# Visiting the attention tiles of a hybrid decoder step from both ends of the width range

### Which function is being tuned?

```python
score = jnp.where(kpos[None, :] <= qpos[:, None], score, -jnp.inf)
_, idx = lax.top_k(score, topk)
...
logits = jnp.einsum('btngd,btknd->btngk', qg, k_sel) * (HEAD_DIM ** -0.5)
logits = logits + rel_bias[t5_bucket(qpos - idx)]
p = jax.nn.softmax(jnp.where(valid, logits, -jnp.inf), axis=-1)
o = jnp.einsum('btngk,btknd->btngd', p, v_sel)
```

### What was edited?

The order of the tiles was 16, 15, 14, ..., 1, 0. It becomes 16, 15, 0, 14, 1, 13, 2, 12, 3, 11, 4, 10, 5, 9, 6, 8, 7. Tiles 0 and 1 load no mask, so the count that a mask load is waited for with is worked out from the new order. The step numbers of the convolution and of its LayerNorm stay as they are.

```diff
-TILE_ORDER = [LAST] + list(range(LAST - 1, -1, -1))
+TILE_ORDER = [LAST] + [x for i in range(LAST // 2) for x in (LAST - 1 - i, i)]
...
-        masks_loaded = lambda n: 16 * (n // 2 + (1 if n % 2 else NH))
+        masks_loaded = lambda n: 16 * (sum(1 for m in range(n % 2, n + 1, 2) if TILE_ORDER[m] >= 2) + (0 if n % 2 else NH - 1))
```

### What does the profiler show before the change?

How to read it: one execution, slowest core, us unless ns; L and a number is a source line. 1 busy time by engine, 2 the same in 40 slices (tenths; PEclk the granted TensorE clock), 3 DMA queues, 4 the chain that set the end, 5 groups by cost and what they waited for, 6 DMA issues and landing times. The chain is left out here.

```text
span 1676.4 us, 27980 instructions
## 1 busy us (share of the span) xinstructions
PE 1498.1 (89%) x10518; PEld 1275.7 (76%) x10518; DVE 1011.1 (60%) x2123; ACT 696.3 (42%) x1238; POOL 417.8 (25%) x270
## 2 busy tenths in 40 slices
PE   5788988998998969999799999999999988469998
PEld 5686888987998949999766777776666766358886
DVE  3342898888998979888724344445565754334222
ACT  3344512234112263232126555556566656354331
POOL 2111223441123912322131011011223323043220
PEclk9999998999999999999979999999999999789999
DMA  7742265220338522224391315401112122395542
GB/s 236 221 113 51 47 105 124 74 76 25 93 98 284 127 83 64 76 56 121 119 223 48 65 53 116 103 14 35 40 46 88 56 72 78 91 213 164 176 151 94
DMA packets 183354, 172.69 MB, mean 103 GB/s; under 512 B 58956, under 2 KB 155348, under 8 KB 182700
## 3 DMA queue, kind: packets, MB, share of 16 engines
q1 hardware_dynamic: 176572, 152.91, 34.3%
q10 hardware_dynamic: 6136, 16.95, 3.4%
q0 software_dynamic: 512, 1.05, 0.2%
HBM read 109.35 MB, written 58.19 MB: 100 GB/s over the span
## 5 line engine op out<-in xcount | busy, mean ns | idle before, releaser
L845 PE MATMUL psum<-xh,wh 128*128 128x384 f32 (+1 forms) x1040 | 347.2, 334 | 20.3 <-ACT hst L782 10.8
L845 PE MATMUL psum<-xh,wl 128*128 128x384 f32 (+1 forms) x1040 | 343.7, 330 | 0.0
L845 PE MATMUL psum<-xl,wh 128*128 128x384 f32 (+1 forms) x1040 | 343.5, 330 | 0.0
L1436 ACT ACTIVATE pts<-psT 128x512 f32<-128x512 f32 (+1 forms) x302 | 167.1, 572 | 250.9 <-PE psT L1717 228.8
L1606 DVE CUSTOM_DVE_ANT_0 L<-psU,mask 128x512 f32<-128x512 f32 (+3 forms) x260 | 143.3, 593 | 129.7 <-PE psU L1711 125.3
L845 PEld LDWEIGHTS psum<-xh,wh 128*128 128x128 f32 x1040 | 199.3, 192 | 23.3 <-ACT hst L782 13.6
L1733 PE MATMUL psO<-pts,vs 128*64 128x128 f32 x2176 | 181.2, 287 | 27.4 <-ACT pts L1436 27.4
L845 PEld LDWEIGHTS psum<-xl,wh 128*128 128x128 f32 x1040 | 199.3, 192 | 0.0
L845 PEld LDWEIGHTS psum<-xh,wl 128*128 128x128 f32 x1040 | 198.9, 191 | 0.0
L995 DVE TENSOR_SCALAR_CACHE_REDUCE hit<-scores,T 128x1792 bf16<-128x1792 f32 (+8 forms) x120 | 184.6, 1539 | 11.7 <-issue 0.9
L693 POOL TENSOR_TENSOR wl<-uw,wh 128x1024 fp32r<-128x1024 f32 x44 | 121.5, 2762 | 277.0 <-ACT wh L730 277.0
(11 more groups left out here) (269 smaller groups left out, 2473.8 us busy)
## 6 DMA issues: line engine op xcount, KB each, us to landing
uw<-in_w_in SPq DMA_DIRECT2D x28, 512.0 KB
uw<-in_w_in SPq DMA_DIRECT2D x32, 256.0 KB
qt<-d_q SPq DMA_DIRECT2D x16, 512.0 KB, 4.0
xst<-in_x_prompt SPq DMA_DIRECT2D x15, 512.0 KB, 4.2
xr<-in_x_prompt SPq DMA_DIRECT2D x15, 512.0 KB, 4.4
out_y_prompt<-fin SPq DMA_DIRECT2D x15, 512.0 KB, 3.0
gate<-d_ga SPq DMA_DIRECT2D x17, 256.0 KB, 4.5
d_mix<-mix SPq DMA_DIRECT2D x17, 256.0 KB, 2.2
```

The costliest lines, as they stand in the source:

```text
L845: last = nc.tensor.matmul(u[:, 0:k * P], a[:, w % 2, cc, :], x[:, s0:s0 + k, cc, :], start=(cc == 0 and e == 0), stop=(cc == KC - 1 and e ...
L1436: A.activation(out, src, ACT.Copy).then_inc(act_pt, 1)
```

### What were the times without the change?

| | us |
|---|---|
| median of 3 runs | 1675.13 |
| range of the runs | 1675.01 to 1680.53 |
| profiled execution, its own time | 1678.09 |
| profiled execution, span of the trace | 1676.4 |
| TensorE busy | 1498.1 (89%) |
| VectorE busy | 1011.1 (60%) |
| ScalarE busy | 696.3 (42%) |
| GpSimd busy | 417.8 (25%) |

### What was expected?

TensorE was taken to bound the attention stage while tiles are wide, and to starve in the narrow tail. The terms 24 + 5 + 10 - 8 gave 31 us slower: 1704 us, range 1681 to 1722.

### Did it help?

The edit cost 3.4% of the run time.

The changed kernel took 1733.07 us (median, 1730.27 to 1738.89) against 1675.07 (1674.67 to 1680.53): a ratio of 1.0343 with an interval of 1.0306 to 1.038, so 58 us slower. The profiled execution took 1730.63 us, its span is 1729.0; the profile of the kernel before is of an execution of 1678.09 us, so the two traces lie 52.5 us apart and not 58.

What follows compares the result with a forecast made beforehand.

Steps and rivals of the forecast that it cites:

- the convolution's windows: Convolution quarters 1 and 3, on tiles 0 and 1: TensorE waits about 12 us for window loads, twice, 24 us.
- the clock: Attention and convolution stage, behind the two waits for windows: some 5 us lost to a lower TensorE clock.
- late bias bands: Behind narrow tiles 2, 3 and 4: waits of about 6, 4 and 2 us, less some LayerNorm work, 10 us.
- the 8 us given back: Narrow tail of attention: about 8 us regained, for tile changes between narrow tiles and for the clock.
- The other side: Wide work fills the tail's gaps and windows land in time: some 15 us back, 1660 us; faster by over 0.5%: 0.07.

### Why was the prediction wrong?

The direction and the main mechanism were right, the size was not: 29 us over the old time were predicted, 58 measured, and the range ended at 1722 us. The attention and convolution stage of the trace grew by 52 us where the sum had 31 (24 for the convolution's windows, 5 for the clock, 10 for late bias bands, less 8 given back). Two terms failed: the 8 us given back, which did not come, and the wait for the windows, which was too short.

- **Main cause: the load of the convolution's windows, right in kind, mis-sized.** The prediction gave two waits of about 12 us, 24 us together, because narrow steps leave TensorE at the convolution before its windows have landed. They measured 15.7 and 14.4 us, 30.1 together: the load took 19.3 us, not 17, and TensorE stood there after 3.5 and 5.0 us. Part of this was a misread row: the prediction had the DMA engines busy to about 967 us, but the row that it names shows them at nine tenths until 970.6 us, 21 us after the load's start, which would have given waits of about 16 us. With the windows of those two quarters not loaded, the kernel took 1704.7 us instead of 1733.1, 28 of the 58 us. With the convolution moved onto wide tiles it took 1748.6 us, since then the query behind that load came late (38.6 us of waits for three tiles): the load itself, at a time when only a narrow tile covers it, is the cause.
- **Clock behind the waits for windows: 5 us predicted, not shown as a cost of theirs.** TensorE's busy time in the stage rose by 7.2 us for the same instructions, and the granted clock was 0.50 from 966 to 970 us, behind the first wait. But without the loads of the windows the busy time did not fall (523.3 us from tile 15's first product on, against 523.1). So the rise cannot be put down to these two waits alone; how it divides is open.
- **Late bias bands: the sum near, the reason half wrong.** The band is the bias with the mask added, which GpSimd makes for a tile once the tile two before it is finished. The prediction summed waits of 6, 4 and 2 us behind tiles 2, 3 and 4 and took 2 us off for LayerNorm work in between: 10 us. The waits for VectorE rose by 13.1 us, nearly all behind tiles 2 (4.1) and 3 (9.9), none worth naming behind tile 4. LayerNorm work did not shorten them but made them longer: GpSimd had it queued behind the band, and VectorE wanted it before the tile's logits. With the LayerNorm spaced four steps apart the waits fell from 14.2 to 5.6 us and the time to 1719.5 us.
- **The step that failed: "I give about 8 us back".** Nothing came back. All of TensorE's idle time other than the waits for windows and for VectorE's reading of the logits was 47.7 us before (48.8 less 1.1) and 49.3 after (93.7 less 30.1 and 14.2). The prediction itself said that a narrow step's gaps are its own chain and move with it, and that held: 27.4 and 25.8 us for ScalarE's copies. Nor did the clock come back: its mean in the stage fell from 0.97 to 0.93. This credit and the windows are the two large errors: 9.6 and 6.1 us of the 21 that the sum fell short; the bands make 3.1 and the clock 2.2.
- **The remaining 6 us** between the stage's 52 and the medians' 58 are scatter between executions: the profiled one of the changed kernel (1730.6 us) lies 2.4 us under its median, that of the kernel before (1678.1) 3.0 over its own.
- **The other side** (wide neighbours fill the gaps, 1660 us) did not happen. With the convolution on wide tiles and query, mask and band made as early as VectorE's last read allows, the new order took 1687.1 us, 0.2 to 0.6% over the old one, its waits inside the steps unchanged at 26.1 us.

### What carries over to other kernels?

Before reordering tiles of unequal size, list what is started at a tile's end and how long it takes (here 19 us of windows, 11 us to a band), and compare it with the shortest tile that will stand behind it; fixed step numbers move onto other tiles with the order. Putting long and short work side by side did not by itself fill the gaps of an engine that takes its work in order (short waits of 27.4 us before, 25.8 after); that the other tile's instructions, placed inside those gaps, would fill them was not tried. When a wait is moved off one consumer, look at what is queued behind the same load: moving the convolution alone made it worse, and of the kernels run here only the one that also loads the tile itself earlier took the waits away.

### What did the runs show that was not expected?

- Two GpSimd operations of 0.2 and 1.65 us, whose input had been there for 10 us, and the LayerNorm work of VectorE that waited for them held TensorE for 4.3 us beyond the late band, by their place behind a 4.05 us operation; spacing such work four steps apart instead of three cut these waits from 14.2 to 5.6 us.
- A load of 512 KB that lands in 4.2 us (median) took 12 us when issued behind the windows' loads on the same queue, with the DMA engines full at about 209 GB/s. It did so in the kernel before as well (12.2 us), where wide steps hid it.
